# A decoder layer on one core: two first tiles per input chunk, a split first transfer, later squares of the norm

## What was changed

Each chunk of the input is now multiplied with a quarter of tile 0 and a quarter of tile 1 in turn, and the weight quarters are loaded and split in that order. The products of tile 0 wait for each block of the input's low part instead of for four. The first chunk comes in two transfers (two blocks each), the first of them ahead of the first weights. During the first chunks ScalarE and VectorE split seven weight quarters instead of three. The squares move from the splits of quarters 3 to 6 to those of the next tile (quarters 7 to 10), and the three additions from quarters 6, 8 and 9 to quarters 11, 12 and 13. The place of the sum in TensorE's program stays.

```diff
@@ -304,10 +304,12 @@
 
         eng.wait_ge(mm_done, 8 * i + 4 * b + 4 + SPLIT)
 
-    def quarter_products(pe, q0, k, out, rhs, first, n, start, stop):
+    def quarter_products(pe, q0, k, out, rhs, first, n, start, stop, ready=None):
 
         pe.wait_ge(hi_done, q0 + k + 2 * RAW + 1)
         for j in range(QT):
+            if ready is not None:
+                pe.wait_ge(ready, first + j + 1)
             a = hi[k % SPLIT][:, j]
             pe.matmul(out, a, rhs[0][:, first + j, 0:n], start=start and j == 0, stop=False)
             pe.matmul(out, a, rhs[1][:, first + j, 0:n], start=False, stop=False)
@@ -493,15 +495,20 @@
         @block.sync
         def _(sp):
             def first_quarter(n):
-                s, r = n // 2, n % 2
-                sp.dma_start(raw[:, s, QT * r:QT * r + QT].rearrange("p a b -> p (a b)"),
-                             a_halves[s][:, QT * P * r:QT * P * (r + 1)]).then_inc(raw_in[s][r], 16)
+                s, b = n // 2, n % 2
+                h, r = 2 * b + s // 2, s % 2
+                sp.dma_start(raw[:, s, QT * b:QT * b + QT].rearrange("p a b -> p (a b)"),
+                             a_halves[h][:, QT * P * r:QT * P * (r + 1)]).then_inc(raw_in[s][b], 16)
+
             sp.dma_start(gain[:], gains).then_inc(gain_in, 16)
-            for c in range(4):
+            sp.dma_start(x[:, 0:2], xT[:, 0:2]).then_inc(gain_in, 16)
+            first_quarter(0)
+            sp.dma_start(x[:, 2:QT], xT[:, 2:QT]).then_inc(x_in[0], 16)
+            first_quarter(1)
+            for c in range(1, 4):
                 sp.dma_start(x[:, QT * c:QT * c + QT], xT[:, QT * c:QT * c + QT]).then_inc(x_in[c], 16)
-                first_quarter(c)
-            for n in range(4, 2 * RAW):
-                first_quarter(n)
+                first_quarter(2 * c)
+                first_quarter(2 * c + 1)
             for t, src in ((dw, w_dwT), (cvec, conv_vecs), (bias, sb_bias), (pages, page_table)):
                 sp.dma_start(t[:], src).then_inc(vec_in, 16)
             sp.dma_start(st[:, 0:KC * DEC * PADC], stateT.rearrange("p j b t -> p (j b t)")).then_inc(vec_in, 16)
@@ -622,17 +629,20 @@
 
             act.wait_ge(fill0, 3)
             nc.scalar.activation(root[:, 0:2], eps[:], ACT.Copy, scale=1.0)
-            act.wait_ge(gain_in, 16)
+            act.wait_ge(gain_in, 32)
 
             def x_square(j):
                 nc.scalar.square(sqs[:, j, :], x[:, j, :]).then_inc(x_sq, 1)
             for c in range(4):
-                act.wait_ge(x_in[c], 16)
                 for j in range(QT * c, QT * c + QT):
+                    if j >= 2:
+                        act.wait_ge(x_in[c], 16)
                     nc.scalar.activation(h2[0][:, j, :], x[:, j, 0:LIVE], ACT.Copy, scale=gain[:, 0, j:j + 1])\
                         .then_inc(raw_h_hi, 1)
-                if c < AHEAD:
-                    split_hi(act, 0, c)
+                    if j % QT == 1:
+                        split_hi(act, 0, 2 * c)
+                if c < 3:
+                    split_hi(act, 0, 2 * c + 1)
 
             def copy_out(b):
                 def f(i):
@@ -691,14 +701,12 @@
                 act.wait_ge(t_added, 2 * (g + 1))
                 nc.scalar.activation(e[:], z[:], ACT.Exp).then_inc(a_ready, 1)
 
-            for k in range(4):
-                split_hi(act, 0, AHEAD + k)
-                for j in range(3 * k, 3 * k + 3):
-                    x_square(j)
             for t in range(1, 2 * PAIR_Q):
                 for k in range(4):
                     step = 4 * (t - 2) + k - LATER
                     split_hi(act, 8 * (t // 2), 4 * (t % 2) + AHEAD + k)
+                    for j in range(3 * k, 3 * k + 3 if t == 1 else 0):
+                        x_square(j)
                     if step == 0:
                         act_root(act, root, 1, D, 0, NT)
                     j = norm_at(step - 1)
@@ -791,8 +799,10 @@
             for _ in range(5):
                 pe.matmul(ps[:, 6, :].rearrange("p (a b) -> p a b", a=4), ones[:], spread(ones[:], 1, 4),
                           start=True, stop=True)
-            pe_tile_follow(pe, 0, 0, h2, LIVE, raw_h_lo, 0)
-            pe_tile(pe, 0, 1, h2, LIVE)
+            for r in range(4):
+                for b in range(2):
+                    quarter_products(pe, 0, 2 * r + b, ps[:, b, 0:LIVE], h2, QT * r, LIVE, r == 0, r == 3,
+                                     None if b else raw_h_lo)
             for r in range(4):
                 quarter_products(pe, 8, r, ps[:, 2, 0:LIVE], h2, QT * r, LIVE, r == 0, r == 3)
                 if r == LATER - 1:
@@ -947,19 +957,22 @@
         def _(dve):
             dve.sem_inc(lo_done, 2 * RAW)
             dve.sem_inc(glu_done, 1)
-            dve.wait_ge(gain_in, 16)
+            dve.wait_ge(gain_in, 32)
             for c in range(4):
-                dve.wait_ge(x_in[c], 16)
                 for j in range(QT * c, QT * c + QT):
+                    if j >= 2:
+                        dve.wait_ge(x_in[c], 16)
                     dve.wait_ge(raw_h_hi, j + 1)
                     nc.vector.scalar_tensor_tensor(out=h2[1][:, j, :], in0=x[:, j, 0:LIVE], scalar=gain[:, 0, j:j + 1],
                                                    in1=h2[0][:, j, :].bitcast(F32), op0=ALU.mult,
                                                    op1=ALU.subtract).then_inc(raw_h_lo, 1)
-                if c < AHEAD:
-                    split_lo(dve, 0, c)
+                    if j % QT == 1:
+                        split_lo(dve, 0, 2 * c)
+                if c < 3:
+                    split_lo(dve, 0, 2 * c + 1)
 
             def q_out(t):
-                tile_done(dve, t // 2, t % 2)
+                tile_done(dve, t // 2, t % 2 if t > 1 else 1)
                 bank = t if t < 4 else t % 2
                 nc.vector.scalar_tensor_tensor(out=qkv[:, t, 0:LIVE], in0=ps[:, bank, 0:LIVE], scalar=HD ** -0.5,
                                                in1=rstd[:, 0:LIVE], op0=ALU.mult, op1=ALU.mult)\
@@ -971,19 +984,19 @@
                     dve.wait_ge(x_sum, sums)
                 nc.vector.tensor_tensor(sqs[:, into:into + QT, :], sqs[:, into:into + QT, :],
                                         sqs[:, more:more + QT, :], ALU.add).then_inc(x_sum, 1)
-            for k in range(4):
-                split_lo(dve, 0, AHEAD + k)
-                j = KD - 4 + k
-                nc.vector.tensor_tensor(sqs[:, j, :], x[:, j, :], x[:, j, :], ALU.mult).then_inc(x_sq_dve, 1)
-            add_squares(0, QT, 2 * QT, 0)
             for t in range(1, 2 * PAIR_Q):
                 for k in range(4):
                     step = 4 * (t - 2) + k - LATER
                     split_lo(dve, 8 * (t // 2), 4 * (t % 2) + AHEAD + k)
-                    if t == 1 and k == 1:
+                    if t == 1:
+                        j = KD - 4 + k
+                        nc.vector.tensor_tensor(sqs[:, j, :], x[:, j, :], x[:, j, :], ALU.mult).then_inc(x_sq_dve, 1)
+                    if t == 2 and k == 0:
+                        add_squares(0, QT, 2 * QT, 0)
+                    if t == 2 and k == 1:
                         dve.wait_ge(x_sq_dve, 4)
                         add_squares(2 * QT, 3 * QT, 3 * QT, 0)
-                    if t == 1 and k == 2:
+                    if t == 2 and k == 2:
                         add_squares(0, 2 * QT, 3 * QT, 2)
                     if step == 0:
                         dve_rstd(dve, NT, root, rstd, tmp, 1, D, 0)
```

## The computation

```
xp = concat(meta_tokens(16), x_prompt(256)); xs = x_sample(8)      # 280 tokens of 2048 channels, float32
h = rmsnorm(x, norm_mix_g)                                          # x * rsqrt(mean(x^2) + 1e-6) * g
q, k, v, glu, gate_a, gate_c = split(h @ w_in)                      # 72 tiles of 128 columns
attn = stick_breaking(q, k, v); conv = conv_branch(glu)
x = x + (sigmoid(gate_a) * (attn @ w_pa) + sigmoid(gate_c) * (conv @ w_pc)) @ w_out
x = x + peer_ffn(rmsnorm(x, norm_ffn_g))                            # product-key experts, 16384 rows
y = rmsnorm(x, norm_final_g)
```

## The kernel as it stood

| what | value |
|---|---|
| time, median of 3 runs | 2195.8 us (2193.88 to 2196.39) |
| profiled execution, its own time | 2195.59 us |
| its span | 2193.8 us |
| TensorE busy | 2171.6 us (99%) |
| VectorE busy | 1655.6 us (75%) |
| ScalarE busy | 1216.9 us (55%) |
| `hi` cast (line 295), mean | 620 ns |
| `lo` subtraction (line 300), mean | 694 ns |
| TensorE busy from 10 to 15 us | 3.63 of 5.00 us |
| DMA from 15 to 20 us | 392 GB/s |

### One profiled run, no edit

The page is one execution under the profiler, slowest core; times in us unless marked ns, Lnnn a source line. Parts: engine busy times, 40 slices in busy tenths (PEclk is TensorE's granted clock), DMA queues, the critical chain, the costliest instruction groups (busy, mean ns, idle before and its releaser), DMA issues.

```text
span 2193.8 us, 55776 instructions
## 1 busy us (share of the span) xinstructions
PE 2171.6 (99%) x16562; PEld 2131.2 (97%) x16562; DVE 1655.6 (75%) x3037; ACT 1216.9 (55%) x2220; POOL 688.9 (31%) x516
## 2 busy tenths in 40 slices
PE   9999999999999999999999999999999999999998
PEld 8999899999999999999999999999999999999997
DVE  8788788887766767888885444476678888888887
ACT  6445366667455445555555444444555665565664
POOL 0321100002011000788888888400255222111120
PEclk9999999999999999999999999999999999999999
DMA  7887766666556556777877888698889998888885
GB/s 244 288 291 244 247 196 213 215 227 213 182 185 206 177 170 182 186 178 188 187 180 174 204 184 182 160 337 280 239 277 325 331 335 311 278 294 298 297 285 189
DMA packets 337994, 514.37 MB, mean 234 GB/s; under 512 B 87276, under 2 KB 126564, under 8 KB 337772
## 3 DMA queue, kind: packets, MB, share of 16 engines
q1 hardware_dynamic: 263244, 427.59, 61.1%
q0 software_dynamic: 58016, 71.54, 13.0%
q10 hardware_dynamic: 16640, 14.16, 2.1%
HBM read 487.87 MB, written 25.24 MB: 234 GB/s over the span
## 4 chain that ended last, share of the span: by engine, by line
PE 76%; DVE 1%; DMA 0%; ACT 0%; issue 0%; DVEq 0%; SPq 0%; ACTq 0%
PE ps L2178 18%; PE ps L313 15%; PE ps L316 15%; PE ps L312 15%; PE ps L2182 10%; DMA raw<-weights 0%; PE ps L2202 0%; PE ps L1395 0%; DVE x L2159 0%; ACT hi L295 0%; PE ps L2211 0%; DVE lo L300 0%; DVE x L2100 0%; DVEq L2214 0%; DVE work L384 0%
## 5 line engine op out<-in xcount | busy, mean ns | idle before, releaser
L300 DVE TENSOR_TENSOR lo<-raw,hi 128x512 fp32r<-128x512 f32 x1504 | 1026.7, 694 | 461.8 <-ACT hi L295 432.1
L295 ACT CAST hi<-raw 128x512 fp32r<-128x512 f32 x1504 | 924.7, 620 | 712.5 <-PE ps L316 439.1
L312 PE MATMUL ps<-h_hi,hi 128*128 128x264 f32 (+1 forms) x3200 | 821.7, 286 | 1.4 <-DVE h_lo L955 1.4
L313 PE MATMUL ps<-h_lo,hi 128*128 128x264 f32 (+1 forms) x3200 | 820.2, 286 | 0.0
L312 PEld LDWEIGHTS ps<-h_hi,hi 128*128 128x128 f32 x3200 | 601.8, 188 | 8.0 <-issue 6.1
L313 PEld LDWEIGHTS ps<-h_lo,hi 128*128 128x128 f32 x3200 | 602.0, 188 | 0.3 <-issue 0.2
L316 PE MATMUL ps<-h_hi,lo 128*128 128x264 f32 (+1 forms) x3200 | 523.3, 285 | 2.1 <-DVE lo L300 2.0
L1737 POOL DMA_INDIRECT w_spill<-chosen,widx x256 | 441.1, 1723 | 265.9 <-DVE widx L1962 186.8
L2178 PE MATMUL ps<-whl,hi 128*128 128x432 f32 x2048 | 488.3, 360 | 2.1 <-ACT half_sum L1823 1.6
L316 PEld LDWEIGHTS ps<-h_hi,lo 128*128 128x128 f32 x3200 | 444.3, 188 | 3.9 <-DVE lo L300 3.6
L2178 PEld LDWEIGHTS ps<-whl,hi 128*128 128x128 f32 x2048 | 347.6, 190 | 10.4 <-issue 1.7
(11 more groups left out here) (299 smaller groups left out, 1706.6 us busy)
## 6 DMA issues: line engine op xcount, KB each, us to landing
raw<-u_tiles SPq DMA_DIRECT2D x512, 256.0 KB
raw<-expert_v SPq DMA_DIRECT2D x512, 256.0 KB
raw<-weights SPq DMA_DIRECT2D x480, 256.0 KB
w_spill<-zeros ACTq DMA_DIRECT2D x16, 864.0 KB, 5.9
wld<-w_spill SPq DMA_DIRECT2D x32, 432.0 KB, 4.4
qb<-q_spill POOLq DMA_DIRECT2D x8, 512.0 KB, 6.1
w_spill<-chosen,widx POOLq DMA_INDIRECT x256
u_spill<-ust SPq DMA_DIRECT2D x128, 24.0 KB
```

The source lines that it names most:

```text
L295: nc.scalar.copy(hi[k % SPLIT][:], raw_quarter(k)).then_inc(hi_done, 1)
L300: nc.vector.tensor_tensor(lo[k % SPLIT][:], raw_quarter(k), hi[k % SPLIT][:].bitcast(F32), ALU.subtract).then_inc(lo_done, 1)
L312: pe.matmul(out, a, rhs[0][:, first + j, 0:n], start=start and j == 0, stop=False)
L313: pe.matmul(out, a, rhs[1][:, first + j, 0:n], start=False, stop=False)
```

## Measured

The edit hardly moved the run time (+0.33%).

The changed kernel takes 2204.37 us (median of 5 runs, 2201.11 to 2206.85) against 2195.8 us (5 runs, 2193.88 to 2196.61). The ratio is 1.0033, with a 95% interval of 1.0022 to 1.0043, so it is 4.8 to 9.4 us slower.

A forecast was written before the change was run, and what follows sets the result against it. The prediction took the matrix engine, busy almost throughout after its first inputs, as the bound. It added the norm's sum starting 1.8 us later, with nothing later absorbing it: 2195.8 + 1.8 = 2197.6 us, between 2194.0 and 2202.0.

The forecast's parts named there:

- the gain of 2.4 us at the start: First eleven weight quarters on TensorE: 17.0 us against 14.6 at steady pace; two tiles per chunk remove nearly all 2.4.
- a first product that came earlier: Kernel start: an earlier first product brings nothing, as warm-up products hold the matrix engine until 8.35 us either way.
- the additions would then be late: Before the norm's sum: TensorE idles some 4.2 us for the additions; the sum begins 1.8 us later than before.
- the third addition, put at 29.1 us: VectorE before the norm's sum: ScalarE finishes at about 23.4 us, then three subtractions (0.6) and three additions (1.25), about 29.1.
- the likeliest case: Whole kernel: only the sum's 1.8 us later start is added, giving 2197.6 us; chance 0.79 for within 0.2%.
- strongest way to a loss: After 4.2 idle us TensorE runs at half speed: 3 us more, 2200.6; slower by over 0.2% had chance 0.17.

## Review

### Why the prediction was wrong

**The main cause is the pause before the norm's sum, and the clock that falls in it.** The change moves the squares and their three additions one tile later, while the sum keeps its place in TensorE's program. TensorE waited 5.35 us for the third addition, the granted clock fell from 1.00 to 0.50 in that wait, and the sum took 3.50 us instead of 1.68. Behind it the changed kernel was 4.97 us late, and its profiled execution ended 5.5 us later than the one before. Moving the squares alone, in the kernel before, lengthened it by a ratio of 1.0027 (the whole change: 1.0033); with the whole change and a sum that did not wait (it read a constant), the ratio was 0.9997.

**Right: the gain of 2.4 us at the start, and that it would be lost.** The prediction said that two tiles per chunk would bring TensorE to the sum about 2.4 us earlier. It came there at 24.6 us instead of 27.27, 2.7 earlier: 2.4 from eleven quarters without a hole, 0.3 from a first product that came earlier, for which the prediction allowed nothing. Times at the start differ by about 0.5 us between executions: in another trace with the old order of products TensorE came to the sum at 26.79. It also said that the additions would then be late. They are what sets the start of the sum, so moving the products forward only lengthened the pause: with the squares alone moved, the sum began at 29.96 after a pause of 3.41 us, with the whole change at 30.09 after 5.35.

**Mis-sized: the third addition, put at 29.1 us, ended at 30.03.** The prediction added up ScalarE's casts and squares as if all the inputs were there. A cast waited 1.11 us, until 19.27, for its weights, and nine of the twelve squares stood behind it in the program. With the squares alone moved the same cast waited 1.11 us until 19.14. In the kernel before, squares were ahead of that cast and used that time. So the sum began 2.82 us later than before, not 1.8.

**Failed: that the clock holds in the likeliest case.** The prediction named a slow TensorE after the pause as its strongest way to a loss, priced it at 3 us and 2200.6, and left it out of its sum of 2197.6 without a row that spoke for a full clock. The clock did fall, and of what the sum missed at the start it was the largest term: 1.82 us in the norm's sum and 0.33 in the products after it. With five idle products put into the pause the granted clock stayed at 1.00 and TensorE was 2.59 us late instead of 4.97, of which 0.3 is a slightly earlier start of the sum. With 1.0 for the late addition and 2.15 for the clock the forecast would have been about 2200.8, which is what the trace of the start supports (2195.8 + 4.97). That lies inside the predicted range, 2194.0 to 2202.0. The measured median of 2204.37 is 3.6 us above it: the prediction also carried the loss at the start to the end with nothing added, and this is the part that stays open.

**Open: the upper part of the loss.** By the measured times the loss is 4.8 to 9.4 us, which just takes in the 4.97 us that the start explains; the medians lie 8.6 apart. In later series the kernel before had medians of 2196.85 and 2197.09 us, so about 1 us of the 8.6 may be a low median of five runs. In the profiled execution of the whole change, the fastest of its five, nothing much is added: it is 5.4 us late at the first product of the last stage and 5.5 at the last. With the squares alone moved, the last stage did add to the loss: its first product was 5.6 us late (1547.3 us against 1541.7) and its last 9.8 (2187.7 against 2177.9). Of these 4.3 us, 1.1 went at a wait at 1793 us, and 3.2 near the end, where the clock fell once more. TensorE with the squares alone moved, the same products in the kernel before, and a window with the squares alone moved:

```profile
2176.70 4.51 PE L2204 MATMUL ps<-same,gacc 128*128 128x16 f32 x32
...
2188.38 0.62 PE L2210 MATMUL ps<-total,ones 128*128 128x264 f32 x2
```

```profile
2170.00 3.67 PE L2202 MATMUL ps<-same,gacc 128*128 128x16 f32 x32
...
2178.51 0.62 PE L2208 MATMUL ps<-total,ones 128*128 128x264 f32 x2
```

```profile
2180.00:2182.00 2.00, 2.00 (x9) 0.50 0.00 0
```

The lateness grows from 6.70 to 9.87 us between these lines. ScalarE's waits for expert rows do not explain the stage: 19.7 us of them with the squares alone moved and 3.9 in the kernel before, but 25.6 with idle products in the pause and 26.3 with the squares on GpSimd, where the stage added 0.4 and 0.1 us to the lateness. The four other executions of the whole change have no trace, so whether the clock fell in them once more near the end is not shown. Their mean granted clock, 0.993 to 0.995, is below the 0.996 of the profiled one.

**Open too: what the new order of the start is worth by itself.** With a constant in place of the added squares, so that TensorE did not wait for them, the changed kernel was 2.7 us ahead of the kernel before at the sum, 1.6 at 66 us and 3.6 at the first product of the last stage; at the end it showed no lead. But the constant changes the norm's factor and so the expert rows that are used, and the kernel before with the same constant also lost more than 5 us in the last stage of its trace. With the squares on GpSimd the values were those of the reference, but GpSimd slowed VectorE and the lead was lost: the sum began at 29.0 with no pause, and the ratio was 1.0008 (0.9998 to 1.0017).

### What to carry to other kernels

When work is moved later on one engine, look where its result is waited for: if that place in the other engine's program does not move too, every microsecond gained ahead of it becomes idle time. In an engine that runs in program order, look also at which transfer the instruction ahead of the moved work waits for. A pause of some microseconds on TensorE must be priced with the slow products that may follow it; here they cost 2.15 us after a pause of 5.35 and 2.80 after one of 3.41. The clock can fall at other places too, in some executions and not in others, so what a change at the start is worth is better read from how late one and the same instruction comes than from the end of a single execution.

### What the runs showed of the hardware

- The granted clock fell from 1.00 to 0.50, that is from 2.4 to 1.2 GHz, in both long pauses, of 5.35 and of 3.41 us. It came back only while products ran again, at about 34.3 us in the first case and 35.7 in the other (worked out from the window readings 0.86 for 34 to 35 us and 0.57 for 34 to 36). It held through pauses of 0.74 and 1.00 us. The Trainium skill ("TensorE: Matmul & The Clock Gate", section "What's actually happening") gives these two levels, the lower for an idle array and the higher for a busy one; in these two pauses the trace agrees.
- The length of a pause alone does not tell whether the clock falls. All seven traces have a pause of 2.0 us at about 500 us. Shortly after it the granted clock was down to 0.50 in four of them (the kernel before, the whole change, the squares alone moved, and the kernel before with the constant), and it held in the other three. With the squares alone moved it also fell at about 2179 us, where TensorE showed no pause and was at 32 products of 16 columns.
- While GpSimd multiplied blocks of 128x280, VectorE's operations with two inputs slowed: two scaled differences of 128x264 from 0.89 to 1.68 us, a subtraction of 128x512 from 0.68 to 1.14. The Trainium skill ("SBUF — State Buffer", section "SBUF: two separate sides") says that a VectorE operation with two inputs in SBUF and a GpSimd operation that reads SBUF exclude each other for a whole instruction; these durations agree.
